# Block additions for the compressed keys and values at other places in VectorE's order, and separate PSUM banks for the compressed scores

## The diff under test

A new stage, `Blocks`, takes the block additions and the swaps out of `Compress`. It stands behind `Ahead` in the stage order, and it also hangs on `pkv` as a stage beside it. The additions of the keys run on VectorE inside `pkv`, at its step 2 (behind the low part of the last `pkv` tile, ahead of the two query tiles). Those of the values run after the two query tiles and before the gates. The compressed scores use four of the five `aux` banks instead of `acc` banks.

```diff
 class CompressedSoftmax(Stage):
-        self.ts = [k.take_acc() for _ in range(4)]
+        self.ts = [k.take_aux() for _ in range(4)]
...
             for t in banks:
-                k.open_acc(pe, t)
+                k.open_aux(pe, t)
...
-                        mm = pe.matmul(k.acc(banks[e])[:, at:at + NCMP],
+                        mm = pe.matmul(k.aux(banks[e])[:, at:at + NCMP],
...
-                            mm.then_inc(k.acc_full, 1)
+                            mm.then_inc(k.aux_full, 1)
...
-            k.wait_acc_full(dve, t)
+            k.wait_aux_full(dve, t)
...
-            dve.tensor_tensor(x, x, k.acc(t)[:, 0:4 * NT * NCMP].rearrange("p (h n) -> p h n", h=4), ALU.add).then_inc(k.acc_drained[t % NA], 1)
+            dve.tensor_tensor(x, x, k.aux(t)[:, 0:4 * NT * NCMP].rearrange("p (h n) -> p h n", h=4), ALU.add).then_inc(k.aux_drained[t % NX], 1)
...
+class Blocks(Stage):
+    def __init__(self, k, host, src, swapped, raw_ready, staged, closed):
+        super().__init__(k)
+        host.beside = self
...
+    def swap(self, pool):
+        (as Compress.swap before)
+    def place(self, dve, b):
+        k = self.k
+        self.raw_ready(dve, b)
+        first = VECS[("pe_k", "pe_v")[b]]
+        for swap in range(2):
+            if swap:
+                dve.wait_ge(self.swap_done[b], 32)
+            for parity in range(2):
+                (eight additions for each swap, as in Compress.vector before)
...
+    def vector_step(self, dve, i):
+        if i == 2:
+            self.place(dve, 0)
+
+    def vector(self, dve):
+        self.place(dve, 1)
...
 class Compress(Stage):
     def vector(self, dve):
         k = self.k
-        for b in range(2):
-            self.raw_ready(dve, b)
-            (the additions, b = 0 for keys, b = 1 for values)
         for b in range(2):
             x, t = self.raw[:, b, :], self.tmp[:, b, :]
...
     def tensor(self, pe):
-            pe.wait_ge(self.staged_ready, 16 * (b + 1))
+            pe.wait_ge(self.blocks.staged_ready, 16 * (b + 1))
...
         ahead = Ahead(k)
+        blocks = Blocks(k, pkv, (kc, vc), kv_swap, lambda e, b: k.wait_acc_drained(e, pkv.ts[2 * b + 1]), staged,
+                        chid[:, 1, 248:249])
...
-        tb.swap, load.last_of_compress = cmp_.swap, cmp_
+        tb.swap, load.last_of_compress = blocks.swap, cmp_
```

More of the change, by code:

```diff
@@ L1470, in vector @@
         for b, t in enumerate(self.ts):
-            k.wait_acc_full(dve, t)
+            k.wait_aux_full(dve, t)
             x = self.table[:, 8 * (b // 2) + b % 2:8 * (b // 2) + 8:2, :]
-            dve.tensor_tensor(x, x, k.acc(t)[:, 0:4 * NT * NCMP].rearrange("p (h n) -> p h n", h=4), ALU.add).then_inc(k.acc_drained[t % NA], 1)
+            dve.tensor_tensor(x, x, k.aux(t)[:, 0:4 * NT * NCMP].rearrange("p (h n) -> p h n", h=4), ALU.add).then_inc(k.aux_drained[t % NX], 1)
         for t in self.ts:
-            k.wait_acc_drained(dve, t)
+            k.wait_aux_drained(dve, t)
         x = self.table.rearrange("p h (i n) -> p (h i) n", n=NCMP)
@@ L1763, in scalar @@
         act.activation(self.hot, self.hot_in, ACT.Copy).then_inc(self.ready, 1)
-class Compress(Stage):
-    def __init__(self, k, src, swapped, raw_ready, staged, raw, tmp, hid, keys_raw, key_norm, keys, values):
+class Blocks(Stage):
+    def __init__(self, k, host, src, swapped, raw_ready, staged, closed):
         super().__init__(k)
-        self.src, self.swapped, self.raw_ready, self.staged = src, swapped, raw_ready, staged
-        self.raw, self.tmp, self.hid = raw, tmp, hid
-        self.keys_raw, self.key_norm, self.keys, self.values = keys_raw, key_norm, keys, values
+        host.beside = self
+        self.src, self.swapped, self.raw_ready, self.staged, self.closed = src, swapped, raw_ready, staged, closed
         self.swap_done = [k.sem(f"halves_swapped_{n}") for n in "kv"]
@@ L1780, in __init__, with tensor_step, scalar_step @@
         self.hid_closed = k.sem("hidden_closed")
+    def swap(self, pool):
+        pool.memset(self.closed, 0.0).then_inc(self.hid_closed, 1)
+        for b in range(2):
+            self.raw_ready(pool, b)
+            for e in range(2):
+                pool.dma_start(self.swapped[b][(1 - e) * HD:(2 - e) * HD], self.src[b][e * HD:(e + 1) * HD]).then_inc(
+                    self.swap_done[b], 16)
+    def place(self, dve, b):
[6 more added lines that the diff above has]
+            for parity in range(2):
+                e = parity ^ swap
+                at = slice(parity * HD, (parity + 1) * HD)
+                src = (self.src, self.swapped)[swap][b][at]
+                for tl in range(2):
+                    for late in range(2):
+                        i0 = src[:, tl, 16 * late:16 * late + 16 * NCMP].rearrange("p (n l) -> p l n", l=16)
+                        c = first + 16 * late + parity
+                        i1 = k.vecs[at, c:c + 15:2].unsqueeze(2).to_broadcast([HD, 8, NCMP])
+                        slot = (2 * e + tl) * NCMP
+                        dve.tensor_tensor(self.staged[b][at, 8 * late:8 * late + 8, slot:slot + NCMP],
+                                          i0[:, parity::2, :], i1, ALU.add).then_inc(self.staged_ready, 1)
+    def tensor_step(self, pe, i):
+        pass
+    def scalar_step(self, act, i):
+        pass
+    def vector_step(self, dve, i):
[3 more added lines that the diff above has]
+        self.place(dve, 1)
+class Compress(Stage):
+    def __init__(self, k, blocks, raw, tmp, hid, keys_raw, key_norm, keys, values):
+        super().__init__(k)
+        self.blocks, self.staged, self.raw, self.tmp, self.hid = blocks, blocks.staged, raw, tmp, hid
+        self.keys_raw, self.key_norm, self.keys, self.values = keys_raw, key_norm, keys, values
         self.tanh_in = k.sem("gelu_inner_ready")
@@ L1793, in take_last_weights @@
         self.u2 = self.k.take_unit(None, 384)
-    def swap(self, pool):
-        pool.memset(self.hid[:, 1, 248:249], 0.0).then_inc(self.hid_closed, 1)
-        for b in range(2):
[L1799 to L1802, removed]
     def vector(self, dve):
         k = self.k
-        for b in range(2):
-            self.raw_ready(dve, b)
[L1808 to L1823, removed]
         for b in range(2):
@@ L1877, in tensor_step @@
             k.wait_aux_drained(pe, self.tt[1])
-            pe.wait_ge(self.hid_closed, 1)
+            pe.wait_ge(self.blocks.hid_closed, 1)
             for g in range(4):
@@ L3175, in build @@
         Gates(k, gate, lambda e: k.wait_acc_drained(e, pg.ts[0]))
-        cmp_ = Compress(k, (kc, vc), kv_swap, lambda e, b: k.wait_acc_drained(e, pkv.ts[2 * b + 1]), staged, craw,
-                        ctmp, chid, keys_raw, key_norm, keys, values)
-        tb.swap, load.last_of_compress = cmp_.swap, cmp_
+        cmp_ = Compress(k, blocks, craw, ctmp, chid, keys_raw, key_norm, keys, values)
+        tb.swap, load.last_of_compress = blocks.swap, cmp_
         nq = SplitProjectNorm(k, 8, xs6, tiles(q2), tiles(q2), lambda i: gain8[:, 0:1], "head_mean", ahead=ahead, beside=cmp_)
```

## What the kernel has to compute

```python
q = rms_norm_2(q.reshape(B, S, N_KV, N_HG, HEAD_DIM), q_gain, QK_EPS)
n_cmp = (S - CMP_BLOCK) // CMP_STRIDE + 1              # 31
cidx = jnp.arange(n_cmp)[:, None] * CMP_STRIDE + jnp.arange(CMP_BLOCK)[None, :]

def compress(t, pe, w1, w2):
    blk = kvh(t)[:, cidx] + pe[:, None, :]
    hid = jax.nn.gelu(jnp.einsum('bnlgd,ldc->bngc', blk, w1.reshape(CMP_BLOCK, HEAD_DIM, CMP_HIDDEN)))
    return jnp.einsum('bngc,cd->bngd', hid, w2)

k_cmp = rms_norm_2(compress(kc, pe_k, c1k, c2k), k_gain[0], QK_EPS)
v_cmp = compress(vc, pe_v, c1v, c2v)
...
# scores of q with k_cmp, a bias by distance, masked softmax, times v_cmp
```

## The kernel as it stood

| What | us |
|---|---|
| Time, median of 3 (2237.55 to 2239.08) | 2238.93 |
| Profiled execution: its own time / its span | 2240.09 / 2238.3 |
| TensorE matmuls, busy | 2119.2 (95%) |
| VectorE, busy | 1096.3 (49%) |
| ScalarE, busy | 787.6 (35%) |
| The slide on the GpSimd queue: issued at / to landing | 1140.09 / 25.3 |
| Swaps of keys and of values issued from | 1148.74 and 1159.94 |
| Swaps, issue to landing, lowest / median / highest | 6.4 / 13.7 / 19.3 |
| Low part of the last `pkv` tile: start / length | 1149.42 / 1.23 |
| Low parts of the two query tiles: start / length | 1160.62 / 2.36 |
| Load of the bias table: issued at / to landing | 1165.70 / 19.3 |
| Last norm of the keys on VectorE ends, first score add starts | 1298.5 |
| Softmax of compressed scores ends on VectorE | 1319.95 |
| The 256 matmuls of `pvs`: start / length | 1306.25 / 30.37 |
| Granted TensorE clock, 1306.5 to 1320 / 1320 to 1340 | 0.89 / 1.00 |

### Its profile

The page is one execution under the profiler, slowest core; times in us unless marked ns, Lnnn a source line. Parts: engine busy times, 40 slices in busy tenths (PEclk is TensorE's granted clock), DMA queues, the critical chain, the costliest instruction groups (busy, mean ns, idle before and its releaser), DMA issues.

```text
span 2238.3 us, 35679 instructions
## 1 busy us (share of the span) xinstructions
PE 2119.2 (95%) x15188; PEld 1640.0 (73%) x15188; DVE 1096.3 (49%) x1784; ACT 787.6 (35%) x1342; POOL 329.6 (15%) x407
## 2 busy tenths in 40 slices
PE   7989999999999999987988989979999789999999
PEld 5857888888766799953877575547788567888887
DVE  4254444445767544437224545563443446666532
ACT  3164323233455322242222326662323334222211
POOL 1441000002124200021010016660211010000000
PEclk9999999999999999996988989999999999999999
DMA  4213232232242100001274220012233112222222
GB/s 164 71 30 99 95 98 90 94 100 91 86 155 76 58 4 4 4 5 57 94 199 157 66 85 1 1 57 94 85 104 123 47 46 90 93 93 95 90 97 85
DMA packets 47837, 178.10 MB, mean 80 GB/s; under 512 B 5391, under 2 KB 5903, under 8 KB 46912
## 3 DMA queue, kind: packets, MB, share of 16 engines
q1 hardware_dynamic: 43488, 154.12, 21.1%
q0 software_dynamic: 4192, 21.70, 3.0%
HBM read 166.30 MB, written 10.55 MB: 79 GB/s over the span
## 4 chain that ended last, share of the span: by engine, by line
PE 88%; DVE 5%; ACT 4%; issue 2%; POOL 1%; DMA 0%; SPq 0%; DVEq 0%; ACTq 0%; POOLq 0%
PE ps L301 20%; PE ps L302 20%; PE ps L306 20%; PE ps L2374 8%; PE ps L787 4%; PE ps L1536 2%; PE ps L1284 2%; PE ps L2387 2%; PE ps L1268 1%; PE ps L1237 1%; ACT arena L1379 1%; PE ps L1852 1%; DVE arena L1340 1%; DVE arena L1324 1%; PE ps L2753 1%
## 5 line engine op out<-in xcount | busy, mean ns | idle before, releaser
L287 DVE TENSOR_TENSOR w_lo<-wring,w_hi 128x1024 fp32r<-128x1024 f32 (+1 forms) x247 | 305.0, 1236 | 317.3 <-ACT w_hi L281 316.4
L281 ACT ACTIVATE w_hi<-wring 128x1024 fp32r<-128x1024 f32 (+1 forms) x247 | 258.3, 1047 | 565.4 <-PE ps L306 560.5
L301 PE MATMUL ps<-ffn_input_hi,w_hi 128*128 128x512 f32 x352 | 139.6, 397 | 0.0
L302 PE MATMUL ps<-ffn_input_hi,w_lo 128*128 128x512 f32 x352 | 139.3, 396 | 0.0
L2374 PE MATMUL ps<-arena 64*64 64x64 f32 x3776 | 127.8, 219 | 3.6 <-issue 2.2
L2374 PEld LDWEIGHTS ps<-arena 64*64 64x64 f32 x3776 | 122.8, 136 | 10.7 <-issue 8.2
L1426 POOL TENSOR_TENSOR arena<-arena 128x512 f32<-128x512 f32 (+3 forms) x160 | 111.3, 720 | 39.9 <-DVE arena L1332 34.8
L2474 ACT ACTIVATE arena<-ps 128x512 f32<-128x512 f32 x94 | 56.1, 597 | 162.7 <-PE ps L2374 162.7
L301 PE MATMUL ps<-mlp_input_hi,w_hi 128*128 128x512 f32 x256 | 101.6, 397 | 0.0
L302 PE MATMUL ps<-mlp_input_hi,w_lo 128*128 128x512 f32 x256 | 101.3, 396 | 0.0
L302 PE MATMUL ps<-mlp_hi,w_lo 128*128 128x512 f32 x256 | 101.3, 396 | 0.0
(11 more groups left out here) (415 smaller groups left out, 4334.1 us busy)
## 6 DMA issues: line engine op xcount, KB each, us to landing
wring<-weights SPq DMA_DIRECT2D x276, 512.0 KB, 3.5
bias_wide_scratch<-bias_line_scratch POOLq DMA_DIRECT2D x1, 4096.0 KB, 25.3
arena<-bias_wide_scratch POOLq DMA_DIRECT2D x1, 4096.0 KB, 19.3
wring<-weights SPq DMA_DIRECT2D x8, 384.0 KB, 3.0
arena<-x_t SPq DMA_DIRECT2D x4, 512.0 KB, 7.7
xn_scratch<-arena POOLq DMA_DIRECT2D x1, 2048.0 KB, 7.4
x_scratch<-arena POOLq DMA_DIRECT2D x1, 2048.0 KB, 8.3
arena<-xn_scratch POOLq DMA_DIRECT2D x1, 2048.0 KB, 8.7
```

The lines of the kernel that those rows point to most:

```text
L281: act.activation(self.w_hi[:, m % SPLIT, 0:n], self.wring[:, g % RING, 0:n], ACT.Copy).then_inc(self.w_hi_ready, 1)
L287: dve.tensor_tensor(self.w_lo[:, m % SPLIT, 0:n], self.wring[:, g % RING, 0:n], self.w_hi[:, m % SPLIT, 0:n].bitcast(F32), ALU.subtract).t ...
L301: pe.matmul(out, hi[:, c, :], src.hi[:, at + c, :], start=(at + c == 0), stop=False)
L302: pe.matmul(out, lo[:, c, :], src.hi[:, at + c, :], start=False, stop=False)
```

## A guess before measuring

The prediction took TensorE (95% busy) to bound the kernel, with gains where it stands still or runs at half clock: 2238.9 - 10.1 (compressed scores) - 2 (blocks) = 2226.8 us, range 2221.0 to 2231.5.

## Timing with the edit

The kernel needs nearly the same time, 0.2% less.

The changed kernel takes 2234.28 us (2232.75 to 2236.7) where the kernel before, on the same chips, takes 2238.64: a ratio of 0.998 with a 95% interval of 0.9972 to 0.9988, so 2.7 to 6.3 us less. The profiled execution spans 2232.0 us.

The account below looks back on a forecast made before the run.

Parts of the forecast that it names:

- the clock's share of the gain: Compressed scores and first value product: full clock without the gap, minus 3.28 us and minus about 1.4 us.
- the wait, its cause and its size: Compressed scores: TensorE waits for the fourth accumulator, cleared late by busy VectorE; banks of their own save 5.39 us.
- the softmax would stay hidden: Compressed scores: the softmax ends earlier and stays hidden under the value products; no size of its own.
- 2 us for the earlier block additions: Compression: keys ready near 1172, not 1178, but query tiles split later; minus 2 us, at best minus 5.8.
- The forecast end of 1185.5: Compression: last key tile near 1182 at 5.9 us to landing, so key product ends near 1185.5, not 1187.7.
- 10.1 + 2 us: Whole kernel: about 10.1 us from the compressed scores plus 2 us from the blocks, taken off 2238.9 us.

## Review

### Why the prediction was wrong: the clock's share of the gain never came, nor did the blocks'

**Main cause of the outcome.** The kernel is about 4.4 us faster (2238.64 to 2234.28) because the compressed scores have banks of their own: TensorE no longer stands still for 5.39 us in their middle. With the banks alone changed the kernel took 2235.29 us against 2238.95, a ratio of 0.9983 (0.9974 to 0.9991), next to 0.998 (0.9972 to 0.9988) for the whole change. With the block additions alone moved it took 2239.92 us, a ratio of 1.0006 (0.9997 to 1.0015), nothing that can be measured.

**Right: the wait, its cause and its size.** The prediction said that the second half of the scores waits for a bank which VectorE clears late, and that banks of their own save 5.39 us. Before, VectorE began the first score adds at 1298.52 and TensorE went on at 1299.28. In the changed kernel all 128 records run without a gap, and the stretch from the first score product to the attention is 5.54 us shorter (47.33 to 41.79). That the softmax would stay hidden held too: it ends at 1312.67, 18.6 us ahead of the attention.

**Wrong: 4.7 us for a clock that would stay full.** The prediction took the slow second half of the scores (7.04 us against 3.76, granted clock 0.50, the lower level of 1.2 GHz) and the slow start of the value products for results of the gap, and added 3.28 and 1.4 us to the gain. But scores and value products are busy for 3.76 + 7.04 + 30.37 = 41.17 us before and for 9.32 + 31.71 = 41.03 us after. In the changed kernel the clock falls from 1.00 to 0.50 between 1294 and 1295 us with TensorE busy in every window, about 5 us after the 31-column products began, and it is back at 1.00 only near 1305. In the kernel before it fell less than 2 us into the gap, 5 to 6 us behind the start of the same products. With the block additions alone moved, where the gap remains, it was at 0.50 from 1294 us on, and the gap began only at 1296. That the fall comes with the narrow products was tested: with 48 products of 496 columns in their place the granted clock stayed at 1.00 throughout, and the value products took 28.85 us instead of 31.71. The trace of the kernel before had a sign of it that I passed over, in the gates' product of 48 columns, which runs from 1158.85 to 1169 without a stop (TensorE's windows: length, busy, clock, DMA share, GB/s):

```profile
1150.00:1160.00 10.00, 10.00 (x50) 1.00 0.97 246
1160.00:1164.00 4.00, 4.00 (x33) 0.84 0.98 302
1164.00:1168.00 4.00, 4.00 (x20) 0.50 1.02 263
```

The low clock is still paid for in the changed kernel: about 1.8 us in the scores (9.32 against twice 3.76) and 2.9 us in the value products (31.71 against 28.85). When it falls and comes back differs from execution to execution: with the banks alone changed the two stretches took 39.40 us together, with the block additions alone moved 42.56. The Trainium skill, "TensorE: Matmul & The Clock Gate", section "What's actually happening", says that a monitor sets the clock by how busy the PE has been recently. The traces agree in so far as what TensorE ran made the difference at this place: 0.50 behind the 31-column products, 1.00 behind the 496-column ones. The same page, section "HAM oscillation — how this bites in real kernels", ties the fall to idle gaps of TensorE; by that reading the clock should have held once the gap was gone, and the measurement above decides against it here.

**Wrong in size: 2 us for the earlier block additions.** The prediction let the keys' blocks be ready earlier and the two query tiles be split later, and it took 5.9 us, the median of the whole stretch, for a weight tile to land; so it had the last key tile near 1182 and the end of the key product near 1185.5. The order of events was as forecast: the first eight additions ended by 1153.5, VectorE then stood on the swapped halves (12.64 us, until 1166.13), the keys' blocks were ready at 1170.2, and the two query tiles were split 9.6 us later than before (1170.20 for 1160.62). The landing was the term that was too small. The weight tiles 1 and 2, which load into the slots that this frees, were asked for at 1171.5 and 1172.6 and the last tile behind them at 1173.0, beside the bias table's load, and they took 7.2, 8.9 and 11.0 us. The kernel before had shown this: its tiles for the same slots, asked for at 1161.9 and 1163.0, took 9.0 to 10.8 us, and the last one 8.2. So TensorE started the key product 7.67 us earlier, waited 4.68 us inside it for tile 1, had the last tile only at 1184.0, and ended at 1185.96. The forecast end of 1185.5 looks close, but that trace had begun this part 1.24 us earlier; counted from the gates' product, the key product ends at 28.35 us instead of 28.81, 0.46 us earlier and not 2. The value blocks' product then waited 3.67 us for its own weights, as before (3.62), and with its 10.06 us for 9.87, both partly at the low clock, the part's gain is 0.2 us (42.30 to 42.09).

That the held slots are what eats the gain was tested: with the two query tiles split ahead of the additions that need the swap, two of the tiles were asked for 10 us earlier, the key product started at 1171.48, ran its 9.46 us in one row, the stretch from the gates' product to the end of the value blocks' product fell to 35.98 us, and the kernel took 2228.43 us, about 6 us less than with the change as made. Some 2 us of that were clock, not wait: the two products were busy for 18.90 us instead of 21.08.

**The sum.** Of 10.1 + 2 us, 5.4 + 0.2 came. Without the 4.7 us for the clock the prediction's sum gives 2231.5 us, and without the 2 us for the blocks as well 2233.5, against the measured 2234.28. In the profiled execution 0.83 us were lost between compression and scores, where the granted clock fell to about half for some 3 us; the four other kernels of the experiments didn't show it there. What is left between 5.6 us and the measured 4.4 us lies within the interval (2.7 to 6.3 us).

### What to carry to other kernels

Take a wait away and you win the wait; count a slow stretch behind it as won only if the rows show that the clock had not fallen for another reason, so look at the granted clock while TensorE is busy, not only after a gap. Price a transfer by its neighbours in time, not by the median of a longer stretch: here the median was 5.9 us, and the tiles in question took 9.0 to 10.8 us already in the kernel before. Before moving work forward on an engine, ask what stands behind it in that engine's order: here a wait for a transfer held two conversions, these held ring slots, and the slots held the weights of the very product that was to start earlier. The cheap order is to let what frees a buffer go first and the wait second.

### What the runs showed of the hardware

TensorE's granted clock went from 1.00 to 0.50 while it ran matmuls of 48 columns (128 rows) without a gap, 3.8 to 3.9 us after their start in all six traces. It did so too while it ran matmuls of 31 columns (64 rows) without a gap, in the four traces that show this: 5.0 to 5.7 us after their start in three, 1.9 us in the one with only the block additions moved. With matmuls of 496 columns (64 rows) in the place of the latter it held 1.00 for 20 us. In the five traces in which it had fallen in the scores, it came back to 1.00 while the value products of 128 columns ran without a gap: about 3 us after they started in the kernel before, about 6 us after in the changed one. It is not only narrow products that it falls with: in one execution it fell for some 3 us behind a pause of 1.8 us, between matmuls of 512 columns, where the other traces have the same pause at 1.00.

The three weight tiles of 512 KB issued at 1171.5 to 1173.0 us, beside the 4 MB load on another queue, landed after 7.2, 8.9 and 11.0 us, against a median of 3.4 us over the whole changed kernel; from 1174 to 1182 us the 16 DMA engines moved some 400 GB/s.
